# Router and last stage of a mixture-of-experts block, rearranged by token tile

### What does this kernel compute?

```python
h = h + merged @ w_out[i]
m = rmsnorm(h, g_moe[i]).reshape(B * S, D)
ids, wts = hierarchical_route(m, w_router_g[i], b_router_g[i], w_router_e[i], b_router_e[i])
h = h + moe_dispatch(m, ids, wts, w_e_gate[i], w_e_up[i], w_e_down[i]).reshape(B, S, D)
n3 = rmsnorm(h, g_ple[i])
h = h + jax.nn.sigmoid(n3 @ w_ple_gate[i]) * (p[i] @ w_ple_proj[i])
return rmsnorm(h, g_final)

def hierarchical_route(xf, w_rg, b_rg, w_re, b_re):
    g_prob = softmax(xf @ w_rg)
    g_idx = top_1(g_prob + b_rg)
    e_prob = softmax((xf @ w_re)[the 8 experts of group g_idx])
    e_local = top_2(e_prob + b_re[g_idx])
    weights = g_prob[g_idx] * e_prob[e_local] / sum(e_prob[e_local])
    expert_ids = g_idx * 8 + e_local
# moe_dispatch: each token's row goes through its two experts, silu(x @ w_gate) * (x @ w_up) @ w_down,
# and the two results are added with their weights
```

### Which lines change?

Router: `w_out`'s last column half is computed tile by tile (`last_columns`), so that a tile's `h` is complete before the next ones. The second norm is taken apart: a tile is multiplied by the gain only (`second_gain`) and turned, and the factor `rstd` is applied to the logits and, by ACT, to the rows for `m_rows`. All turns stand behind the last output product: tiles 0 to 2, then the logits of tiles 0 and 1, the turn of tile 3, and the logits of tiles 2 and 3. The logits come out with tokens on partitions, each tile from 16 matmuls of 144 or 72 columns, and are no longer transposed. Group and experts are chosen together on 9 rows of 8 per token; all groups' experts are ranked and the group's mask is laid over them. The ranking's operands become fp32r, and the operations on two choices become one. The splits of the first two experts' gate and up weights on ACT come behind the exponential. The weights of the two choices (`block_shares`) are computed behind the experts. The writes of `m_rows` move from ACT's queue to SP's.

Last stage: the embedding product moves behind the experts and stays in SBUF (no `pp_rows`). The third norm is taken apart in the same way, with the factor applied as the scale of the sigmoid. The product's rows are handled tile by tile in another order. The last tile's output is computed and written in two halves, on DVE and ACT. Small activations load ScalarE's tables ahead of use. Buffers move in SBUF accordingly.

The diff, cut:

```diff
-            act.dma_start(wpp[:], w_ple_proj[0].rearrange("(k p) n -> p k n", p=P)).then_inc(wpp_in, 16)
-            act.dma_start(gmb[:], g_moe[0:1, :].to_broadcast([P, D])).then_inc(gmb_in, 16)
...
+            def m_top(t):
                 for half in range(2):
                     act.wait_ge(m_mm, 2 * t + half + 1)
                     act.activation(m_hi[:, 4 * half:4 * half + 4, P * t:P * (t + 1)],
                                    bank[MB[2 * t + half]][:].rearrange("p (k s) -> p k s", k=4), ACT.Copy)\
                         .then_inc(op_top, 1)
 
+            def second_root(t):
+                act.wait_ge(h_ok, t + 1)
+                row_root(h[:, t], trash2[:], NT + t, t, h_root)
+            def rows_scaled(t):
+                act.wait_ge(rms_ok, t + 1)
+                act.activation(hn[:, t], hn[:, t], ACT.Copy, scale=rstd[:, NT + t:NT + t + 1]).then_inc(hn_ok, 1)
+            second_root(0)
+            second_root(1)
+            m_top(0)
+            m_top(1)
+            second_root(2)
+            rows_scaled(0)
+            rows_scaled(1)
+            m_top(2)
+            m_top(3)
+            second_root(3)
+            rows_scaled(2)
+            rows_scaled(3)
+            act.activation(trash_e[:], eps[:], ACT.Exp)
-            act.wait_ge(gu_in[0], 32)
-            gate_up_top(0, 0, 0)
-            act.wait_ge(lg_mm, 1)
-            act.activation(lgT[:], bank[2][0:NGRP + NE, :], ACT.Copy).then_inc(lgT_ok, 1)
-            gate_up_top(0, 0, 1)
-            for k in range(2):
-                act.wait_ge(pt2_mm, k + 1)
-                act.activation(pT[:, k], bank[4 + k][:], ACT.Copy).then_inc(pt2_sb, 1)
-            act.wait_ge(gu_in[1], 32)
-            for s in range(2):
-                act.wait_ge(rt_sub, s + 1)
-                act.activation(r8[1 + s][:], r8[1 + s][:], ACT.Exp).then_inc(rt_exp, 1)
-                gate_up_top(1, 1, s)
-            for g in range(8):
-                pp_copy(g)
-            act.wait_ge(pp_sb, 2 * NT)
-            for t in range(NT):
-                act.dma_start(pp_dram[P * t:P * (t + 1), :], pp[:, t]).then_inc(pp_out, 16)
+            act.wait_ge(rt_sub, 1)
+            act.activation(prob[:], prob[:], ACT.Exp).then_inc(rt_exp, 1)
+            act.wait_ge(lg_mm, NT)
+            for u in range(2):
+                act.wait_ge(gu_in[u], 32)
+                for kh in range(2):
+                    gate_up_top(u, u, kh)
...
+            for k in range(2):
+                act.wait_ge(pt2_mm, k + 1)
+                act.activation(pT[:, k], bank[4 + k][:], ACT.Copy).then_inc(pt2_sb, 1)
...
+            def third_square(t):
                 act.wait_ge(h2_ok, t + 1)
-                row_root(h[:, t], trash3[:], 2 * NT + t, t, h2_root)
+                act.activation(fin[:, t], h[:, t], ACT.Square, scale=float(D) ** -0.5,
+                               accum_out=stat[:, 2 * NT + t:2 * NT + t + 1]).then_inc(h2_root, 1)
...
+            for g in range(6):
+                pp_copy(g)
+            third_square(0)
+            pp_copy(6)
+            pp_copy(7)
             third_top(0)
-            third_root(2)
-            third_root(3)
+            third_square(1)
+            third_square(2)
+            third_top(1)
+            third_square(3)
+            act.wait_ge(h2_root, NT)
+            act.activation(rstd[:, 2 * NT:3 * NT], stat[:, 2 * NT:3 * NT], ACT.Sqrt, bias=eps[:]).then_inc(h2_root, 1)
+            act.wait_ge(rms_ok, NT + 1)
...
+                                   ACT.Sigmoid, scale=rstd[:, 2 * NT + t:2 * NT + t + 1]).then_inc(g_sb, 1)
+                    if half == 0 and 0 < t < NT - 1:
                         third_top(t + 1)
+                if t == NT - 1:
+                    act.activation(trash_e[:], eps[:], ACT.Sqrt)
                 act.wait_ge(h3_ok, 2 * t + 2)
-                row_root(h[:, t], fin[:, t], t, t, h3_root)
+                row_root(h[:, t], (fin if t < NT - 1 else y1)[:, t], t, t, h3_root)
+            act.wait_ge(rms_ok, NT + 2)
+            act.activation(fin[:, NT - 1, 512:D], fin[:, NT - 1, 512:D], ACT.Copy, scale=rstd[:, NT - 1:NT])\
+                .then_inc(fin_half, 1)
...
+            dve.wait_ge(x_again, 16)
+            for t in range(NT):
+                dve.wait_ge(w_mm, t + 1)
+                hs = h[:, t, 0:512]
+                dve.tensor_tensor(hs, hs, bank[4 + t][:], ALU.add).then_inc(w_sb, 1)
+            unit_left(U_W + 3)
+            dve.wait_ge(op_top, WR_SPLIT)
+            dve.tensor_tensor(wrs[:, :, RW:2 * RW], wr[:], wrs[:, :, 0:RW].bitcast(F32), ALU.subtract).then_inc(op_rest, 1)
+            dve.wait_ge(gmb_in, 16)
+            def second_gain(t):
+                dve.wait_ge(w_mm, NT + t + 1)
+                hs = h[:, t, 512:D]
+                dve.tensor_tensor(hs, hs, bank[t][:], ALU.add).then_inc(h_ok, 1)
+                dve.wait_ge(w_sb, NT)
+                dve.wait_ge(h_ok, t + 1)
+                dve.tensor_tensor(hn[:, t], h[:, t], gmb[:], ALU.mult).then_inc(hg_ok, 1)
+            def second_inverse(t):
                 dve.wait_ge(h_root, 2 * t + 2)
-                inv_rms(NT + t)
-                dve.wait_ge(gmb_in, 16)
-                dve.scalar_tensor_tensor(hn[:, t], h[:, t], rstd[:, NT + t:NT + t + 1], gmb[:], ALU.mult, ALU.mult)\
-                    .then_inc(hn_ok, 1)
-            dve.wait_ge(x_again, 16)
-            for g in range(2 * NT):
-                t, half = g % NT, g // NT
-                dve.wait_ge(w_mm, g + 1)
-                hs = h[:, t, 512 * half:512 * (half + 1)]
-                ins = dve.tensor_tensor(hs, hs, bank[(4 + g) % 8][:], ALU.add)
-                if half == 0:
-                    ins.then_inc(w_sb, 1)
-                else:
-                    ins.then_inc(h_ok, 1)
-                if g == 0:
-                    unit_left(U_W + 3)
-                if t and half:
-                    second_norm(t - 1)
-            second_norm(NT - 1)
-            dve.wait_ge(op_top, WR_SPLIT)
-            dve.tensor_tensor(wr_lo[:], wr[:], wr_hi[:].bitcast(F32), ALU.subtract).then_inc(op_rest, 1)
-            for t in range(NT):
+                inv_rms(NT + t, 1, rms_ok, t + 1)
+            def m_rest(t):
                 for half in range(2):
                     dve.wait_ge(op_top, WR_SPLIT + 2 * t + half + 1)
                     dst = (slice(None), slice(4 * half, 4 * half + 4), slice(P * t, P * (t + 1)))
                     dve.tensor_tensor(m_lo[dst], bank[MB[2 * t + half]][:].rearrange("p (k s) -> p k s", k=4),
                                       m_hi[dst].bitcast(F32), ALU.subtract).then_inc(op_rest, 1)
 
-            grp, prob, eprob, score, cand, oh1, oh2, esel = r8
-            m1, s1, i1, gw, p1, p2, ps = r1
+            second_gain(0)
+            second_gain(1)
+            second_inverse(0)
+            second_inverse(1)
+            second_gain(2)
+            m_rest(0)
+            m_rest(1)
+            second_inverse(2)
+            second_gain(3)
+            m_rest(2)
+            m_rest(3)
+            second_inverse(3)
...
+            for a in range(2):
+                dve.wait_ge(lg_mm, 2 * a + 2)
+                two = bank[4 + a][:, 0:4 * RW].rearrange("p (t w) -> p t w", t=2)
+                link(dve.tensor_copy(score[:, 2 * a:2 * a + 2].rearrange(flat), two[:, :, RW:2 * RW]))
+                link(dve.tensor_tensor(lg[:, 2 * a:2 * a + 2].rearrange(flat), two[:, :, 0:RW],
+                                       score[:, 2 * a:2 * a + 2].rearrange(flat), ALU.add))
+            link(dve.tensor_tensor(lg[:].rearrange(flat), lg[:].rearrange(flat),
+                                   rstd[:, NT:2 * NT].unsqueeze(2).to_broadcast([P, NT, RW]), ALU.mult))
+            link(dve.tensor_reduce(of_rows(top9), all9(lg), AX_X, ALU.max))
+            dve.tensor_tensor(all9(prob), all9(lg), bc9(top9), ALU.subtract).then_inc(rt_sub, 1)
+            dve.wait_ge(rt_exp, 1)
+            link(dve.tensor_reduce(of_rows(den9), all9(prob), AX_X, ALU.add))
+            link(dve.reciprocal(of_rows(den9), of_rows(den9)))
+            link(dve.tensor_tensor(all9(prob), all9(prob), bc9(den9), ALU.mult))
+            link(dve.tensor_tensor(score[:].rearrange(flat), prob[:].rearrange(flat),
+                                   bias[:].rearrange("p r e -> p (r e)").unsqueeze(1).to_broadcast([P, NT, RW]), ALU.add))
+            first_max(oh[0])
+            link(dve.scalar_tensor_tensor(all9(score), all9(oh[0]), MASKED, all9(score), ALU.mult, ALU.add))
+            first_max(oh[1])
+            def experts(k):
+                return oh[k][:, :, 1:NGRP + 1]
+            group = oh[0][:, :, 0].unsqueeze(3).to_broadcast([P, NT, NGRP, EPG])
+            link(dve.tensor_tensor(both[:], experts(0), experts(1), ALU.add))
+            dve.tensor_tensor(sel[:, 0:NT].rearrange("p t (g e) -> p t g e", g=NGRP), both[:], group, ALU.mult)\
+                .then_inc(sel_ok, 1)
...
+            gate_up_rest(0, 0, 0)
+            extra_blocks()
...
```

(184 more changed lines are left out.)

313 lines of the change are left out of this document (131 added, 182 removed).

### Where does the old version spend its time?

The page is one execution under the profiler, slowest core; times in us unless marked ns, Lnnn a source line. Parts: engine busy times, 40 slices in busy tenths (PEclk is TensorE's granted clock), DMA queues, the critical chain, the costliest instruction groups (busy, mean ns, idle before and its releaser), DMA issues.

```text
span 1275.7 us, 15666 instructions
## 1 busy us (share of the span) xinstructions
PE 1180.1 (93%) x5612; PEld 920.7 (72%) x5612; DVE 856.2 (67%) x1020; ACT 753.7 (59%) x899; POOL 464.1 (36%) x305
## 2 busy tenths in 40 slices
PE   2978999999999999996699999999999999999286
PEld 1766768888888888883477777777777777777175
DVE  4487662233332624346699999999999999999564
ACT  4234563213332322235299999989998999899434
POOL 1002000000000401100168877887788777874000
PEclk9998999999999999998699999999999999999688
DMA  9000221222233243616489999999999999997511
GB/s 354 26 1 1 99 67 66 95 89 90 91 98 99 67 150 98 242 49 262 147 326 382 382 387 384 377 379 392 380 393 384 381 386 388 388 387 301 195 55 50
DMA packets 91177, 283.53 MB, mean 222 GB/s; under 512 B 17409, under 2 KB 51201, under 8 KB 65409
## 3 DMA queue, kind: packets, MB, share of 16 engines
q1 hardware_dynamic: 71536, 263.73, 53.9%
q10 hardware_dynamic: 9200, 10.83, 2.5%
q0 software_dynamic: 10400, 8.42, 2.3%
HBM read 285.29 MB, written 23.33 MB: 242 GB/s over the span
## 4 chain that ended last, share of the span: by engine, by line
PE 86%; DVE 8%; ACT 3%; issue 1%; ACTq 1%; DMA 1%; SPq 0%; POOL 0%; POOLq 0%; DVEq 0%
PE bank L1573 18%; PE bank L1575 17%; PE bank L1574 17%; PE bank L1889 10%; PE bank L1893 9%; PE bank L1880 5%; PE bank L1901 4%; PE bank L1667 1%; PE bank L1698 1%; PE bank L1567 1%; PE bank L1791 1%; DMA y<-y_rows 1%; PE bank L1690 1%; ACTq L646 1%; DVE gu_lo L1345 1%
## 5 line engine op out<-in xcount | busy, mean ns | idle before, releaser
L1345 DVE TENSOR_TENSOR gu_lo<-gu,gu_hi 128x2048 fp32r<-128x2048 f32 x130 | 292.2, 2288 | 36.6 <-ACT gu_hi L899 36.5
L899 ACT ACTIVATE gu_hi<-gu 128x2048 fp32r<-128x2048 f32 x130 | 241.8, 1910 | 0.1
L1205 DVE TENSOR_TENSOR unit_lo<-unit_raw,unit_hi 128x2048 fp32r<-128x2048 f32 (+1 forms) x36 | 80.3, 2231 | 152.9 <-ACT unit_hi L796 152.8
L580 POOL DMA_INDIRECT xg<-m_rows,idx_x x65 | 132.2, 2033 | 72.5 <-PE bank L1880 69.1
L1351 DVE TENSOR_TENSOR dn_lo<-dn,dn_hi 128x2048 fp32r<-128x2048 f32 x65 | 148.3, 2282 | 1.1 <-ACT dn_hi L934 1.1
L1889 PE MATMUL bank<-gu_hi,xs 128*128 128x512 f32 x520 | 137.5, 407 | 4.7 <-issue 3.5
L796 ACT ACTIVATE unit_hi<-unit_raw 128x2048 fp32r<-128x2048 f32 (+1 forms) x36 | 65.5, 1820 | 127.7 <-PE bank L1575 117.3
L1893 PE MATMUL bank<-gu_lo,xs 128*128 128x512 f32 x520 | 128.7, 390 | 0.0
L588 POOL COPY idx_y<-tabs 64x1 int32 (+1 forms) x65 | 124.3, 1912 | 0.0
L934 ACT ACTIVATE dn_hi<-dn 128x2048 fp32r<-128x2048 f32 x65 | 124.1, 1909 | 0.0
L574 POOL COPY idx_x<-toks 64x1 int32 (+1 forms) x65 | 106.2, 1634 | 25.5 <-DVE toks L1417 25.4
(11 more groups left out here) (320 smaller groups left out, 2312.6 us busy)
## 6 DMA issues: line engine op xcount, KB each, us to landing
gu<-in_w_e_gate_dram SPq DMA_DIRECT2D x65, 1024.0 KB, 8.5
gu<-in_w_e_up_dram SPq DMA_DIRECT2D x65, 1024.0 KB, 11.7
dn<-in_w_e_down_dram SPq DMA_DIRECT2D x65, 1024.0 KB, 7.1
unit_raw<-in_w_in_dram SPq DMA_DIRECT2D x20, 1024.0 KB, 5.1
unit_raw<-in_w_gproj_dram SPq DMA_DIRECT2D x8, 768.0 KB, 4.3
unit_raw<-in_w_mla_o_dram SPq DMA_DIRECT2D x4, 1024.0 KB, 4.7
unit_raw<-in_w_out_dram SPq DMA_DIRECT2D x4, 1024.0 KB, 5.0
wpg<-in_w_ple_gate_dram SPq DMA_DIRECT2D x4, 1024.0 KB, 13.6
```

Source lines behind the costliest of these rows:

```text
L580: pool.indirect_dma_start(out=xg[b][0:CAP, :], out_offset=None, in_=m_dram[:, :], in_offset=bass.IndirectOffsetOnAxis(ap=idx_x[b][:], axis=0),
L899: act.activation(gu_hi[b][:, :, c].rearrange("p r k n -> p r (k n)"), gu[u][:, :, c].rearrange("p r k n -> p r (k n)"), ACT.Copy).then_inc ...
L1345: dve.tensor_tensor(*(m[:, :, c].rearrange("p r k n -> p r (k n)") for m in (gu_lo[u], gu[u])), gu_hi[u % 2][:, :, c].rearrange("p r k n - ...
```

### How fast was the old version?

| what | before |
|---|---|
| time, median of 3 runs | 1275.89 us (1275.47 to 1277.06) |
| time of the profiled execution | 1277.49 us |
| its span in the profile | 1275.7 us |
| PE busy | 1180.1 us (93%) |
| PEld busy | 920.7 us (72%) |
| DVE busy | 856.2 us (67%) |
| ACT busy | 753.7 us (59%) |
| POOL busy | 464.1 us (36%) |
| DMA | 283.53 MB, mean 222 GB/s |

### Faster or slower?

Faster: a run takes 2.5% less time than it did.

The changed kernel takes 1243.59 us (1243.44 to 1244.01, 4 runs), the old one 1275.69 us beside it (1275.47 to 1277.06, 4 runs); the ratio is 0.9747 with a 95% interval of 0.973 to 0.9764. The profiled execution of the changed kernel took 1243.48 us, its span is 1241.7 us. The prediction of 1242 us (1231 to 1252) holds the time. The two spans in the profile differ by 34.0 us, the medians by 32.1 us, as the old kernel's profiled execution (1277.49 us) was 1.8 us above its median.

What follows compares the result with a forecast made beforehand. Two serial stretches, the only long places where PE is not full, were taken as the limit. Gains of 22 + 8 + 2 = 32 us from 1275.9 gave about 1244 us; with 2 us for possible shrinking, 1242 us, between 1231 and 1252.

Steps and rivals of the forecast that it cites:

- the 2 us allowed for the stretch between first and third expert: Between the gate products at 628.90 and 646.80 us: the kept 18 us may also shrink, counted with 2 us.
- Router, 22 us forecast: Router stretch, 564.84 to 646.80 us: first gate product comes near 607 us instead of 628.90 us, 22 us early.
- the end of the logits: Router: the logits' stage ends near 579 us; before, the logits' product started only at 585.29 us.
- the first wait behind the output product: Start of the router stretch, put at 564.84 us, with 82 us from there to the gate product at 646.80 us.
- sixteen short matmuls behind the last turn: Router: beyond the output product only the last tile's add, turn and split and sixteen short matmuls are left.
- The later terms: Router after the logits: choice about 12 us, mask near 591 us, then about 16 us to the first gate product.
- the forecast said 2 us less: Router's ranking of experts: doing it in fp32r saves about 2 us more.
- the 18 us between the gate products at 628.90 and 646.80 us: First to second gate product, as the forecast called them: left as they are.
- Last stage, 8 us forecast: Last stage: rows-to-weights delay falls from 13 to about 8 us and later tiles stop making PE wait, together 8 us.
- That it fits into the wait: Last stage: the embedding product fits into the wait for the first experts' rows.
- The other side that the forecast named: Embedding product delays last stage's turn and copies by 20 us, extra blocks eat router gain: 1282 us; slower 0.02.
- The end, 2 us forecast: End of kernel: the 1.28 us table load at 1269.03 us goes and the last tile is halved, 2 us more.

### Why was the prediction right, and where it was not?

**The outcome.** The old kernel had two serial stretches, the router and the last stage, in which PE waited for chains of small work on DVE and ACT; the change shortens both and leaves the experts alone. In the profile the third expert's gate product, from which the experts follow each other without a gap, begins at 628.6 us and not at 646.8 us, 18.2 us earlier. Another 1.2 us come around the extra block, 12.7 us in the last stage up to the end of its gate product, and 1.9 us behind it, together the 34.0 us by which the two spans differ. With the last stage's norm order put back and its embedding product left out, the kernel took 1254.78 us: 21 of the 32 us come from the router (with the embedding product gone from it), the extra block and the halved last tile, and 11 us from the rest of the last stage. The forecast was 1242 us and the time is 1243.59 us. That the sum comes so near is partly luck: the router gave 3 us less than its term and the last stage 5 us more, the 2 us allowed for the stretch between first and third expert did not come, and a low clock, which no term named, stood in four places of the old kernel and is gone from them. It is worth some 6.7 us in all (an estimate: 1.6 us at the logits, 1.4 us at the extra block's last product, 3.7 us at the last stage's gate product, each told below).

**Router, 22 us forecast, 19.1 us measured at the first gate product.** The step that failed is the end of the logits: about 579 us was forecast, and PE ended them at 583.8 us. The forecast took the DVE add at 564.84 us, in the chain of waits, as the first wait behind the output product. It was the add of an earlier tile, released that early; PE first turned a tile at 572.8 us, when that product was all issued. So the stretch behind the product was 8 us shorter than believed. It took 19.8 us from there to the end of the logits (572.8 to 592.6) and takes 11.8 us (572.0 to 583.8). The forecast also counted sixteen short matmuls behind the last turn; there are 32, of two tiles, in 3.8 us. The later terms were nearly right: the choice took 11.1 us where 12 us were forecast, and from the mask to the first gate product it took 14.5 us where 16 us were forecast. Ranking and its neighbours took 4.0 us and not 6.8 us (from the mask to the product that makes the table); the forecast said 2 us less.

Logits that end at 579 us would not by themselves have brought the choice forward. DVE takes them up at 584.26 us, 0.5 us behind their end, because it first inverts the last tile's root, which ACT has ready at 582.0 us, and then writes constants for 1.4 us (from 582.85 us). This second chain is not in the forecast. The constants wait for nothing and could stand earlier, but the logits' end allows only about 0.4 us of gain from that; this was not tried.

**What carries the router's gain.** Of the 14.4 us by which the mask comes earlier, 8.8 us lie in front of the logits' end (592.6 to 583.8 us; 0.9 us of them already in front of the output product's end), 4.3 us between it and DVE's first operation on the logits, where the old kernel transposed them and had splits of the first expert's weights in front, and 1.3 us in the choice. About 1.6 us of the 8.8 us are clock: the first eight of the old kernel's 24 logit matmuls, behind a wait of 6.4 us, took 0.43 us each and the others 0.23 us. In the old kernel alone, moving those splits and four issued writes out of the way made it 4.5 us faster (1271.01 us against 1275.51 us). That the logits are made tile by tile while DVE and ACT finish the last tile is needed: with the logits of the first two tiles moved behind the last turn the changed kernel took 1254.79 us, 11 us more. PE then had 4 us without work, its clock fell from 1.00 to 0.50, and 64 matmuls ran in 13.7 us instead of 7.3 us.

By the Trainium skill, page "TensorE: Matmul & The Clock Gate", section "What's actually happening", a monitor sets PE's clock to 1.2 or 2.4 GHz by how busy PE has been. The trace agrees in kind: the granted clock was 0.50 or 1.00 in the settled stretches, and in the places told of here the low level followed a wait of PE. With the logits moved behind the last turn, PE stayed at 0.50 through 12.3 us in which these short matmuls kept it busy all the time.

**Turns behind the output product or inside it.** The change puts all turns behind the output product. This makes no difference: with the first two turns inside, the kernel took 1243.85 us and not 1243.59 us. The last tile was added 1.5 us earlier, but its turn stands on PE behind the logits of the first two tiles and began at 579.3 us instead of 578.8 us.

**From the first to the third expert.** The forecast left the 18 us between the gate products at 628.90 and 646.80 us as they were, and they did stay (18.8 us after). The forecast called the second of these the second expert's product. It is the third's; the second's begins at 637.20 us and is not in the chain of waits. The number did no harm. The 2 us that were allowed for a shrinking of this stretch did not come.

**Last stage, 8 us forecast, 12.7 us measured.** The term was built of 5 us for an earlier start and 3 us for waits that go away. The start came 6.2 us earlier (6.9 us behind the first rows and not 13.1 us). The product itself became 6.6 us shorter, 46.6 and not 53.2 us, and more than half of this is not a wait but the clock, which the forecast left out. That is the second step that failed: the term was too small by the clock. The old kernel ran at 0.50 for 4 us at the product's start and at 0.66 on average for 5 us behind the wait for the second tile, which cost some 2.0 and 1.7 us (estimates from these clocks); the wait itself was 2.7 us. With the norm whole again in front of the turns the kernel took 1252.87 us, 9.3 us more, and both the wait for the second tile (2.3 us) and a low clock at the start (0.50 for 4 us) were back. With the embedding product cut out, so that PE idled during the load of the experts' rows, it took 1246.82 us, 3.2 us more with 12 us less work; in its trace the first turn and the first nine matmuls of the product ran at the low level, and that accounts for 2.3 us.

**The embedding product.** That it fits into the wait was right: it ran from 1169.6 to 1183.5 us, and the first turn began at 1184.2 us, released by DVE. The other side that the forecast named, that it would stand in front of the last stage and cost 20 us, did not happen. It even pays by keeping the clock up, as the run without it shows.

**The end, 2 us forecast, 1.9 us measured**, from the loaded table and the halved tile together; they were not tried apart.

**Around the extra block, nothing forecast, 1.2 us measured.** Between the third expert's gate product and the first rows of the last stage the changed kernel wins 1.2 us. The trace shows where: the extra block's last product, from its start to the copy of its result, took 4.45 us in the old kernel and takes 3.01 us now. In the old kernel PE stood idle for 2.35 us in front of it, and the clock fell from 1.00 to 0.50 after its first matmuls. In the changed kernel eight turns of the embedding's rows stand in that wait, and the clock stays at 1.00. No run took these turns out again, so the cause is read from the two traces alone.

**What stays open.** How the router's gain divides between the logits by tile, the joint choice of group and experts and the norm that was taken apart was not tried piece by piece.

### What carries over to other kernels?

Before a stretch is sized from the chain of waits, look in the timeline for the moment at which the engine in front of it is really done; the chain may leave that engine several steps earlier. A norm's factor that is constant along a row can be applied behind the product, and work that has no place of its own (here the embedding product, and the logits of finished tiles) belongs in the waits of PE, as it earns twice: it is hidden, and what follows runs at the full clock (the same 64 logit matmuls took 7.3 us so and 13.7 us behind a wait of 4 us). When such work is moved, price the waits that it leaves behind, too.

### What did the runs show of the hardware that was not expected?

A copy of 64 indices on POOL, which stands in front of the first gather, took 0.23 us in the old kernel (at 618.43 us) and 2.12 us in the changed one. The timeline of the changed kernel:

```profile
600.88 2.28 DVE L1498 TENSOR_TENSOR gu_lo<-gu,gu_hi 128x2048 fp32r<-128x2048 f32 x1
601.22 2.12 POOL L595 COPY idx_x<-toks 64x1 int32<-64x1 int32 x1 [7.92 <-DVE toks L1454]
```

The copy ends 0.2 us behind the DVE subtraction, which has both inputs in SBUF. In the old kernel the copy stands beside a small DVE subtraction, which has both inputs in SBUF, too, but takes only 0.23 us:

```profile
618.39 0.23 DVE L1420 TENSOR_TENSOR first_x<-last_x,blk 128x64 f32<-128x64 f32 x1
```

When only the splits of the first expert's weights and four writes were moved in the old kernel, the large subtraction stood there, and the copy took 2.12 us as well. Later in that run the same copy took 5.66 us beside three large subtractions in a row (6.67 us).

By the Trainium skill, page "SBUF — State Buffer", section "SBUF: two separate sides", a DVE operation with two SBUF inputs and a GpSimd operation that reads SBUF lock each other out for the whole instruction. The trace agrees, with 2.12 us beside such an operation of 2.28 us and 0.23 us beside one of 0.23 us. So about 1.9 us of the router's chain may still be won by placing the subtraction behind this copy, which is argued from the rows and was not tried.
